# Prompt attention of a hybrid decoder step: order of transposes and scores on TensorE, and of copies, maxima and exponentials on VectorE and ScalarE

## Reference, cut to what the change touches

The step has an even layer (sparse attention beside a state-space mixer) and an odd layer (gated linear attention), for a prompt of 1024 tokens and 8 short samples. The change acts in the prompt's attention: 8 heads of size 64 in 2 key/value groups, three branches for each block of 128 queries. With `TOP_N = 16` and 16 blocks of 64 keys, the selected branch sees all causal keys.

## Times and profile before

| what | value |
|---|---|
| median of 3 executions | 1957.46 us (1955.84 to 1961.96) |
| the profiled execution's own time | 1960.16 us |
| its span | 1958.4 us |
| PE busy | 1722.7 us (88%) |
| PE weight load busy | 1264.7 us (65%) |
| DVE busy | 709.0 us (36%) |
| ACT busy | 573.9 us (29%) |
| POOL busy | 356.6 us (18%) |
| probabilities transposed (`p_att` read by PE) | starts from 384.8 to 689.5 us |
| PE granted clock, 420 to 695 us | 1.00 |
| PE idle by window of 40 us, 420 to 660 us | 0.16, 0.98, 3.34, 4.75, 3.33, 4.57 us |

### The profile page before, as it was taken

How to read it: one execution, slowest core, us unless ns; L and a number is a source line. 1 busy time by engine, 2 the same in 40 slices (tenths; PEclk the granted TensorE clock), 3 DMA queues, 4 the chain that set the end, 5 groups by cost and what they waited for, 6 DMA issues and landing times. The chain is left out here.

```text
span 1958.4 us, 26120 instructions
## 1 busy us (share of the span) xinstructions
PE 1722.7 (88%) x11058; PEld 1264.7 (65%) x11058; DVE 709.0 (36%) x1182; ACT 573.9 (29%) x1099; POOL 356.6 (18%) x224
## 2 busy tenths in 40 slices
PE   4799588699989989999999768895999999998598
PEld 4345356466666669999887546783667884554385
DVE  2211111255455556630588224221310113444342
ACT  4001111155444442222264222331421112232221
POOL 1111000011000022322598423011000000000142
PEclk8899888799999989999999678997999999999699
DMA  9120373222111001111000354113011101011621
GB/s 335 33 75 1 102 170 76 78 89 87 44 45 45 2 16 48 50 44 47 1 1 1 90 154 158 54 46 114 22 33 32 44 1 43 12 33 65 229 86 60
DMA packets 116632, 130.52 MB, mean 67 GB/s; under 512 B 16630, under 2 KB 88872, under 8 KB 116388
## 3 DMA queue, kind: packets, MB, share of 16 engines
q1 hardware_dynamic: 107844, 124.56, 20.1%
q10 hardware_dynamic: 8320, 4.19, 0.7%
q0 software_dynamic: 352, 0.10, 0.2%
HBM read 107.72 MB, written 23.18 MB: 67 GB/s over the span
## 5 line engine op out<-in xcount | busy, mean ns | idle before, releaser
L154 PE MATMUL banks<-h_T_rest,w_ssd_high 128*128 128x352 f32 x480 | 156.0, 325 | 0.0
L154 PE MATMUL banks<-h_T_high,w_ssd_high 128*128 128x352 f32 x480 | 155.8, 325 | 0.0
L154 PE MATMUL banks<-h_T_high,w_ssd_rest 128*128 128x352 f32 x480 | 155.2, 323 | 0.0
L154 PE MATMUL banks<-w_attn,h_T 128*128 128x408 f32 (+5 forms) x432 | 148.1, 547 | 0.0
L154 PEld LDWEIGHTS banks<-w_attn,h_T 128*128 128x128 f32 (+1 forms) x432 | 73.9, 183 | 73.1 <-issue 55.9
L1165 DVE TENSOR_REDUCE neg_max_att<-banks 128x1 f32<-128x640 f32 (+7 forms) x128 | 88.7, 702 | 83.6 <-PE banks L154 83.3
L154 PE MATMUL banks<-w_qkv,h_T 128*128 128x256 f32 (+1 forms) x576 | 116.4, 381 | 0.5 <-ACT h_T L2270 0.5
L154 PE MATMUL banks<-w_r,h_T 128*128 128x512 f32 (+1 forms) x320 | 116.4, 550 | 0.0
L154 PE MATMUL banks<-h_T,w_qkv 128*128 128x352 f32 x384 | 114.5, 459 | 0.0
L154 PEld LDWEIGHTS banks<-w_qkv,h_T 128*128 128x128 f32 (+1 forms) x576 | 98.3, 181 | 18.9 <-issue 3.9
L154 PE MATMUL banks<-out_even_w_high,mix_high 128*128 128x512 f32 (+1 forms) x216 | 88.6, 410 | 15.0 <-DVE out_even_w_rest L2058 11.0
(11 more groups left out here) (453 smaller groups left out, 3068.0 us busy)
## 6 DMA issues: line engine op xcount, KB each, us to landing
w_mod_late<-in_w_mod_dram SPq DMA_DIRECT2D x8, 2048.0 KB
w_ssd<-in_w_in_even_dram SPq DMA_DIRECT2D x20, 512.0 KB, 3.9
w_mod_rows<-in_w_mod_dram SPq DMA_DIRECT2D x4, 2048.0 KB, 20.9
w_qkv<-in_w_in_odd_dram SPq DMA_DIRECT2D x8, 1024.0 KB, 5.4
xin<-in_x_prompt_dram SPq DMA_DIRECT2D x8, 512.0 KB, 6.2
page_rows<-in_cache_nsa_dram SPq DMA_DIRECT2D x16, 256.0 KB, 2.7
cmp_w<-in_nsa_cmp_w_dram SPq DMA_DIRECT2D x8, 512.0 KB
state_in<-in_state_ssd_dram SPq DMA_DIRECT2D x8, 512.0 KB, 4.3
```

The costliest lines, as they stand in the source:

```text
L154: return nc.tensor.matmul(out, lhsT, rhs, start=start, stop=stop, skip_group_check=True)
```

```diff
                 scores(0)
                 for n in range(len(units)):
+                    turn(n, groups[n])
                     if n + 1 < len(units):
                         scores(n + 1)
-                    turn(n, groups[n])
                     if n:
                         values(n - 1)
                     if n + 1 == len(units):
@@ ScalarE
-                    for x in range(max(len(mine), len(heads))):
-                        if x < len(mine):
-                            copy_group(mine[x])
-                        if x < len(heads):
-                            head_exp(n + 1, heads[x])
+                    for grp in mine:
+                        copy_group(grp)
+                    for g in heads:
+                        head_exp(n + 1, g)
@@ VectorE
-                    for x in range(max(len(mine), len(heads))):
-                        if x < len(heads):
-                            head_max(n + 1, heads[x])
-                        if x < len(mine):
-                            copy_group(mine[x])
+                    for grp in mine:
+                        copy_group(grp)
+                    for g in heads:
+                        head_max(n + 1, g)
```

## The result

The changed kernel takes 2020.14 us (2015.17 to 2022.67, 4 runs) beside 1958.88 us for the kernel before (1955.84 to 1961.96, 4 runs), a ratio of 1.0313 with a 95% interval of 1.029 to 1.0337. It is 61.3 us slower.

A forecast was written before the change was run, and what follows sets the result against it. The prediction took TensorE as the bound, busy 290.65 of 315 us in the prompt's attention. New stalls of 61 us less perhaps 11 us gave +50 us: 2007 us, range 1985 to 2038, chance of slower 0.95.

The forecast's parts named there:

- Main cause: Prompt's attention: transposes leave the gap after a unit's scores, so only the values cover two maxima and an exponential.
- The stall of a unit: TensorE per attention unit: 2.8 us latency less 1.31 us values, 1.5 us at 5 key blocks; 1.0 to 1.9 us otherwise.
- new stalls: Attention units about 91 us, compressed ones some 6; coefficient broadcasts give back 25 and modulation jobs about 11: 61 us.
- What the change gives back: Prompt's attention: old stalls on exponentials and copies no longer behind a maximum, together perhaps 11 us saved.
- issue: TensorE in the prompt's attention: part of its about 24 us of idle time before the change is issue time.
- The clock: TensorE's granted clock, 1.00 before: more idle time could lower it; no size given, only widens the upper side.
- The way to the other side: Prompt's attention: if waits for copies pace the units, prompt copies free the transposes, about 1950 us; chance of faster 0.02.

## Why the prediction of a slower kernel, 2007 us, came out right, and what it left out

**Main cause, shown.** The prediction said that transposes taken out of the gap between a unit's scores and its transposes leave only the values to cover two maxima and an exponential. That is the cause. TensorE's waits on exponentials rose from 8.0 to 59.5 us, in a stage that grew from 308 to 370.5 us; what lies behind it took 1266 us before and 1262 us after. Three pairs of runs pin it down. With TensorE's new order alone, copies and maxima still alternating, the kernel took 2035.6 us, 77 us more than before, so that order is enough for the loss. With copies first alone it took 2011.48 us, 53 us more, but by another wait: its maxima stood behind copies and waited only 5.5 us for scores, where in the changed kernel they waited 73.4 us for scores, so the copies ahead of them held up little there. With the maxima cut to 128 columns the changed kernel gained 28.5 us and the kernel before 7 us. With the products with the values made twice, the kernel before lost 57 us and the changed one 5.6 us: the gap took up the work.

**The stall of a unit, right.** For 5 key blocks the prediction had 2.8 us of latency less 1.31 us of values, a stall of 1.5 us. The timeline shows 1.38 us. Its estimate for the other sizes, 1.0 us at one block to 1.9 us at eight, was near too: where only the values stood in the gap, the stall was 1.00 us at two blocks and 1.80 us at eight, and at one block between 0.61 and 1.59 us. Over all units, less what the coefficient broadcasts and the modulation jobs cover, it summed to 61 us of new stalls; the waits on exponentials measure 59.5 us.

**What the change gives back, about right.** The prediction took off 11 us for old stalls on exponentials and for copies that no longer stand behind a maximum. Measured: 8.0 us of old waits on exponentials were there to be replaced, and waits on copies fell by 2.7 us (12.6 to 9.9). The net of 50 us stands beside 48.6 us of added idle time. The prediction also put part of TensorE's old idle time down to issue; in the stage of the kernel before, waits for other engines make up 21.4 of the 21.7 us.

**The clock, the step that failed.** The sum gave the lower clock no term; it was only said to widen the range upward. The prediction took the clock before as 1.00, but that reading begins at 420 us: from 380 to 420 us it was 0.88 already. In the changed kernel the granted clock of the stage fell from 0.99 to 0.93, and in its first 80 us, where the units are smallest, from 0.97 to 0.80. The same instructions took 13.9 us more busy time, the part of the 62.5 us that the sum did not have. The first 80 us of the kernel before, then the groups of matmuls in the stage (busy time, mean ns of one, idle time before them), first of the kernel before, then of the changed kernel:

```profile
384.00:464.00 80.00, 77.59 (x921) 53.83 (x920) 41.97 (x110) 44.01 (x139) 10.83 (x9) 0.97 0.33 113
```

```profile
L1042 PE MATMUL banks<-const_f,p_att 128*128 128x128 f32 x544 | 83.3, 285 | 15.1 <-DVE p_T_att L1170 8.3 <-ACT p_T_att L1110 4.3 <-ACT p_att L1104 2.0
L154 PE MATMUL banks<-p_T_att,kv_rows 128*64 128x128 f32 x1056 | 71.6, 279 | 0.0
```

```profile
L1042 PE MATMUL banks<-const_f,p_att 128*128 128x128 f32 x544 | 88.1, 294 | 70.0 <-ACT p_att L1104 55.0 <-DVE p_T_att L1169 6.1 <-ACT p_att L1101 4.5
L154 PE MATMUL banks<-p_T_att,kv_rows 128*64 128x128 f32 x1056 | 74.7, 286 | 0.0
```

The transposes (L1042) took 4.8 us more. The products with the values took 3.1 us more and the coefficient broadcasts 3.0 us (25.3 to 28.3 us), but these lie in the gap, where a longer product shortens the wait behind it. Two units of one block in the changed kernel show it. At a granted clock of 1.00 (408.7 to 412 us) values of 0.44 us left a stall of 0.86 us; at 0.50 (400 to 403.3 us) values of 0.69 us left 0.61 us. Both add up to 1.30 us. So less than 13.9 us of the loss may be clock, and more of it stalls; no run parts the two. That 50 us of predicted net stalls met 48.6 us of added idle time so closely is therefore partly luck.

A single transpose shows the two levels, 272 ns at 2.4 GHz and up to 476 ns at 1.2 GHz. That the stalls brought the low level, and not chance, is borne out by two runs of the changed kernel: with the maxima cut to 128 columns the clock of the stage was 0.97, and with the gap filled by doubled values 0.99 again. The Trainium skill, in TensorE: Matmul & The Clock Gate, Part 1, What's actually happening, says that the gate follows how busy the engine has recently been and knows two levels, half and full; over whole stages the traces here agree, with 0.99 at 286 busy of 308 us and 0.93 at 300 of 370.5 us. Within the stage the idle time alone does not tell the clock: the changed kernel's first 80 us had 14.8 us idle and a clock of 0.80, the next 80 us 13.5 us idle and 1.00. The trace of the kernel before already hinted at the small units, as the stage's first 10 us ran at a granted clock of 0.73.

**The way to the other side, refuted.** The prediction named as its strongest rival that waits for copies pace the units and prompt copies would gain about 8 us. Those waits were 12.6 us in all before. Copies ahead of maxima and exponentials, with TensorE's order left as it was, took 2011.48 us, 53 us more than before: the maxima stood behind transposes and copies and the scores of large units waited for the exponentials (38.2 us). Only inside the new TensorE order is copies first the better choice, by 15.5 us.

**What stays open.** How the 14 us of clock and the 48.6 us of idle time share out over small and large units was not tested apart. From one compressed unit's maxima to the next, the first query block took 29.0 us instead of 20.4 us and the seventh 61.0 instead of 50.9 us. Small units lose nearly as many microseconds as large ones, with less idle time (5.9 us in the changed kernel's 384 to 412 us, 12.0 us in its 627 to 688 us) and a lower clock (0.67 and 0.96). Why the clock fell so much further there was not tested.

## What to carry to other kernels

In a software pipeline over in-order engines, list for each step on the bounding engine what latency follows it elsewhere, and what work stands between it and the step that needs the answer. A reordering that removes no work is priced by what it takes out of that gap: latency less the remaining work, unit by unit, plus what the broken-up activity costs in clock. To test such a price, shorten the latency and fill the gap in both orders. Where the gap was covered, the shorter latency gains little and the added work costs in full; where it was not, the shorter latency gains and much of the added work is free.

## What the runs showed of the hardware beyond expectation

The clock of the stage fell with stalls of only 1 to 2 us each: it was 0.93 with 70.3 us idle of 370.5 us, 0.91 with 78.7 of 387 us (TensorE's order alone, window below), 0.97 with 47.7 of 337 us (short maxima) and 0.99 with 29.7 of 378 us (doubled values). The doubled products with the values, 64.8 us of busy time in the order before, cost the changed kernel 5.6 us: TensorE's idle time fell by 40.6 us, and the stage ran at 0.99 in place of 0.93.

```profile
384.00:771.00 387.00, 308.27 (x3278) 225.29 (x3280) 161.70 (x302) 153.71 (x377) 27.87 (x22) 0.91 0.13 45
```
